# Weights of the input projection converted to bf16 by GpSimd's loads instead of by VectorE

## The edit

The staging tiles and VectorE's casts of the first stage are gone. GpSimd issues the loads, from float32 in memory into the bf16 tiles: fourteen in a row at its start, the first eight feature blocks one by one in chunks 6 to 13, and each later one after the features eight before it are through. There are eight feature weight tiles in place of three, and each load has a semaphore of its own (the feature tiles one each). SyncE keeps x and BM.

```diff
--- before.py
+++ after.py
@@ -75,7 +75,7 @@
     with contextlib.ExitStack() as st:
         sb = lambda name, shape, dtype: st.enter_context(nc.sbuf_tensor(name, shape, dtype))
         pt = lambda name, shape, dtype: st.enter_context(nc.psum_tensor(name, shape, dtype))
-        NW, NT = 3, 3
+        NT = 8
         NH = 8
         cb = sb("cb", [128, 1024], BF16)
         on0 = sb("on0", [128, 64], BF16)
@@ -90,7 +90,6 @@
         sq = sb("sq", [128, 8 * 512], BF16)
         Rl = sb("Rl", [128, 512], F32)
         R = sb("R", [128, 2, 512], F32)
-        wst = sb("wst", [128, NW, 8 * 128], F32)
         Wk = sb("Wk", [128, 8 * 512], BF16)
         Wv = sb("Wv", [128, 8 * 512], BF16)
         Wq = sb("Wq", [128, 8 * 512], BF16)
@@ -129,10 +128,10 @@
 
         ld_c, ld_sm, ld_bm = T.sem("ld_c"), T.sem("ld_sm"), T.sem("ld_bm")
         ld_xs = [T.sem("ld_xs%d" % i) for i in range(2)]
-        ld_w = [T.sem("ld_w%d" % i) for i in range(NW)]
+        ld_w = [T.sem("ld_w%d" % i) for i in range(14)]
+        ld_f = [T.sem("ld_f%d" % i) for i in range(NT)]
         cst_rdy, esk_rdy = T.sem("cst_rdy"), T.sem("esk_rdy")
         sq_rdy, psr_rdy, rl_rdy, r_rdy, xw_rdy, xwo_rdy = (T.sem(n) for n in ("sq_rdy", "psr_rdy", "rl_rdy", "r_rdy", "xw_rdy", "xwo_rdy"))
-        w_rdy = T.sem("w_rdy")
         grp_rdy, ev_dve, ev_act = T.sem("grp_rdy"), T.sem("ev_dve"), T.sem("ev_act")
         sq2_rdy, psn_rdy, exl_rdy, ex_rdy, nrm_rdy = (T.sem(n) for n in ("sq2_rdy", "psn_rdy", "exl_rdy", "ex_rdy", "nrm_rdy"))
         lg_rdy, lgs_rdy, p_rdy, od_rdy, pv_rdy, den_rdy, dnl_rdy, dnr_rdy, ob_rdy = (T.sem(n) for n in (
@@ -197,27 +196,13 @@
             return 256 if key[0] == "KB" else 512
 
         def sync_prog(e):
-            def load_w(i):
-                if i >= NW:
-                    e.wait_ge(w_rdy, i - NW + 1)
-                e.dma_start(out=kc_view(wst[:, i % NW, :], 8),
-                            in_=T.w_in.rearrange("(kc p) c -> p kc c", p=128)[:, :, wcols[i]:wcols[i] + 128]).then_inc(ld_w[i % NW], 16)
-
             def load_x(c):
                 e.wait_ge(xw_rdy, c - 1)
                 e.dma_start(out=cview(xs, c), in_=T.hT.rearrange("(kc p) t -> p kc t", p=128)[:, :, tok0[c]:tok0[c] + ntok[c]]).then_inc(ld_xs[c % 2], 16)
-            for i in range(4):
-                load_w(i)
-            for i in range(4, 8):
-                load_w(i)
             load_x(2)
-            for i in range(8, 14):
-                load_w(i)
             e.dma_start(out=BM[:], in_=T.biasM.rearrange("p (i c) -> p i c", i=2)).then_inc(ld_bm, 16)
             for c in range(3, NC):
                 load_x(c)
-            for i in range(14, len(wcols)):
-                load_w(i)
 
             for i in range(4):
                 e.wait_ge(st_k[i], 16 * NC)
@@ -231,7 +216,25 @@
                 e.wait_ge(ob_rdy, k + 1)
                 e.dma_start(out=T.ob_d[:, :, k * 128:(k + 1) * 128].rearrange("i p t -> p i t"),
                             in_=obo[:, k % 2, :].rearrange("p (i t) -> p i t", i=4)).then_inc(st_ob[k % 2], 16)
+
+            def load_w(i, dst, done):
+                e.dma_start(out=dst, in_=T.w_in.rearrange("(kc p) c -> p kc c", p=128)[:, :, wcols[i]:wcols[i] + 128]).then_inc(done, 16)
+
+            def load_f(f):
+                if f >= NT:
+                    e.wait_ge(grp_rdy, grp[("F", f - NT, 3)] + 1)
+                load_w(W_F + f, wtv[f % NT], ld_f[f % NT])
+            for i in range(4):
+                load_w(i, Wkv[:, :, i * 128:(i + 1) * 128], ld_w[i])
+            for i in range(4):
+                load_w(4 + i, Wvv[:, :, i * 128:(i + 1) * 128], ld_w[4 + i])
+            load_w(W_B, Wkbv, ld_w[W_B])
+            load_w(W_B + 1, Wvbv, ld_w[W_B + 1])
+            for i in range(4):
+                load_w(W_Q + i, Wqv[:, :, i * 128:(i + 1) * 128], ld_w[W_Q + i])
             for c in range(NC):
+                if 6 <= c < 6 + NT:
+                    load_f(c - 6)
                 if c >= 1:
 
                     e.wait_ge(xw_rdy, c + 1)
@@ -252,6 +255,8 @@
                     e.dma_start(out=feats[f][1][:, tq * 512:(tq + 1) * 512], in_=fo[:, tq, :]).then_inc(st_fo[tq], 16)
                 if f < 4:
                     out_unit(12 + f)
+                if f + NT < NF:
+                    load_f(f + NT)
 
         def pe_prog(e):
             def ps_free(g):
@@ -316,7 +321,7 @@
                 e.wait_ge(xw_rdy, c + 1)
                 for pp in range(4):
                     if c == 0:
-                        e.wait_ge(w_rdy, pp + 1)
+                        e.wait_ge(ld_w[pp], 16)
                     group(("K", c, pp), n, [(Wkv[:, kc, pp * 128:(pp + 1) * 128], xv[:, kc, :]) for kc in range(8)])
                     if pp == 0 and late is not None:
                         headnorm(late)
@@ -329,14 +334,16 @@
                         logits(k, 1)
                 for bl in range(n // 128):
                     if c == 0:
-                        e.wait_ge(w_rdy, 8)
+                        for i in range(4, 8):
+                            e.wait_ge(ld_w[i], 16)
                     group(("V", c, bl), 512, [(xv[:, kc, bl * 128:(bl + 1) * 128], Wvv[:, kc, :]) for kc in range(8)])
                     if bl in (1, 2) and k is not None:
                         values(k, bl - 1)
                 if c == 0:
                     continue
                 if c == 1:
-                    e.wait_ge(w_rdy, W_Q)
+                    e.wait_ge(ld_w[W_B], 16)
+                    e.wait_ge(ld_w[W_B + 1], 16)
                 group(("KB", c), 256, [(Wkbv[:, kc, :], xv[:, kc, 256:512]) for kc in range(8)])
                 g = grp[("VB", c)]
                 ps_free(g)
@@ -347,7 +354,8 @@
                 if c % 4 == 0:
                     tq = c // 4 - 1
                     if c == 4:
-                        e.wait_ge(w_rdy, W_F)
+                        for i in range(4):
+                            e.wait_ge(ld_w[W_Q + i], 16)
                     e.wait_ge(xwo_rdy, c)
                     for i in range(4):
                         group(("QB", tq, i), 512, [(Wqv[:, kc, i * 128:(i + 1) * 128], xwov[:, kc, tq * 512:(tq + 1) * 512]) for kc in range(8)])
@@ -355,7 +363,7 @@
                             headnorm(("QB", tq, i - 1))
                     late = ("QB", tq, 3)
             for f in range(NF):
-                e.wait_ge(w_rdy, W_F + f + 1)
+                e.wait_ge(ld_f[f % NT], 16 * (f // NT + 1))
                 for tq in range(4):
                     group(("F", f, tq), 512, [(wtv[f % NT][:, kc, :], xwov[:, kc, tq * 512:(tq + 1) * 512]) for kc in range(8)])
                     if late is not None:
@@ -370,15 +378,6 @@
                         values(11 + f, tq)
 
         def dve_prog(e):
-            def cast_w(i, dst):
-                e.wait_ge(ld_w[i % NW], 16 * (i // NW + 1))
-                e.tensor_copy(out=dst, in_=kc_view(wst[:, i % NW, :], 8)).then_inc(w_rdy, 1)
-
-            def cast_f(f):
-                if f >= NT:
-                    e.wait_ge(grp_rdy, grp[("F", f - NT, 3)] + 1)
-                cast_w(W_F + f, wtv[f % NT])
-
             def norm_x(c, kcs):
                 n = ntok[c]
                 xsv, xv = cview(xs, c), cview(xw, c)
@@ -447,11 +446,7 @@
             e.memset(epsb[:], EPS).then_inc(cst_rdy, 1)
             e.wait_ge(ld_sm, 16 * 4)
             e.tensor_scalar(out=gq8[:], in0=gt[:, 0:1], scalar1=0.125, scalar2=None, op0=ALU.mult).then_inc(cst_rdy, 1)
-            for i in range(4):
-                cast_w(i, Wkv[:, :, i * 128:(i + 1) * 128])
             norm_x(0, range(8))
-            for i in range(4):
-                cast_w(4 + i, Wvv[:, :, i * 128:(i + 1) * 128])
             for c in range(NC):
                 k = unit_of(c)
                 keys_out(c, 0)
@@ -472,10 +467,6 @@
                     add_bias(k, 1)
                     denominator(k)
                 if c == 0:
-                    cast_w(W_B, Wkbv)
-                    cast_w(W_B + 1, Wvbv)
-                    for i in range(4):
-                        cast_w(W_Q + i, Wqv[:, :, i * 128:(i + 1) * 128])
                     e.wait_ge(cst_rdy, 2)
                     e.wait_ge(esk_rdy, 1)
                     e.wait_ge(ld_bm, 16)
@@ -499,11 +490,7 @@
                     for i in range(1, 4):
                         norm_first(("QB", c // 4 - 1, i))
                         q_last(c // 4 - 1, i - 1)
-            cast_f(0)
-            cast_f(1)
             for f in range(NF):
-                if f + 2 < NF:
-                    cast_f(f + 2)
                 if f < 5:
                     for tq in range(4):
                         key = ("F", f, tq)
```

## The computation

```python
def _layer(x, norm_w, w_in, q_gain, k_gain, sinks, w_branch, w_out, rel_bias):
    b, lp, _ = x.shape
    xn = _rmsnorm(x, norm_w)
    proj = jnp.einsum('bld,dp->blp', xn, w_in)
    qa, ka, va, za, qbq, kbk, vbv, zb, gates = jnp.split(proj, SPLIT_POINTS, axis=-1)
    oa = _merge_heads(_stick_breaking(_heads(qa, SB_HEADS), _heads(ka, SB_HEADS),
                                      _heads(va, SB_HEADS))).astype(x.dtype)
    ob = _merge_heads(_sliding_window_gqa(_heads(qbq, SW_HEADS), _heads(kbk, SW_KV_HEADS),
                                          _heads(vbv, SW_KV_HEADS), q_gain, k_gain,
                                          sinks, rel_bias)).astype(x.dtype)
    branches = jnp.stack([oa * jax.nn.silu(za), ob * jax.nn.silu(zb)], axis=2)
    y = jnp.einsum('blgc,gcd->blgd', branches, w_branch)
    g = jax.nn.sigmoid(gates.reshape(b, lp, N_BRANCH, D_MODEL))
    merged = jnp.sum(g * y, axis=2)
    return x + jnp.einsum('bld,de->ble', merged, w_out)
```

## The kernel as it stood

| | |
|---|---|
| time, median of 3 runs | 2098.39 us (2095.3 to 2148.4) |
| the profiled execution | 2091.95 us, span 2089.5 us on core 5 |
| cores in it | 2076.7 to 2089.5 us, granted clock 0.934 to 0.941 |
| busy shares | TensorE 84%, ScalarE 67%, VectorE 27%, GpSimd 12% |
| feature loop's matmuls | 466.5 to 686.8 us |
| load of a weight block, SyncE's queue | 42 of 512 KB, 5.0 us to landing (4.3 to 16.5) |
| load of an x chunk, SyncE's queue | 15 of 2048 KB, 12.0 us to landing |
| store of K, GpSimd's queue | 64 of 128 KB, 2.0 us to landing |
| cast of a feature weight block, VectorE | 28, 694 ns each |

### Its profile

One profiled execution on the slowest core, in us unless ns is written; L12 is line 12 of the kernel. 1 busy time (PEld: TensorE's weight loads), 2 busy tenths in 40 slices (PEclk: granted clock), 3 DMA queues, 4 the chain that ended last, 5 costly groups with the idle time before them and its releaser, 6 DMA issues. The chain is left out here.

```text
span 2089.5 us, 37650 instructions; the slowest of 8 cores (2076.7 to 2089.5 us)
## 1 busy us (share of the span) xinstructions
PE 1759.0 (84%) x14064; PEld 732.5 (35%) x14064; DVE 555.0 (27%) x822; ACT 1395.3 (67%) x1673; POOL 240.6 (12%) x325
## 2 busy tenths in 40 slices
PE   2898888888999488898988989899899899893597
PEld 1343333333444133333333333334333333332243
DVE  3454455545110020211121120302201202111354
ACT  2354545433333388999989999999999999991000
POOL 0222222212333000000000000000000000000453
PEclk9999999999999678999999999999999999997699
DMA  8633333313443411212221221313212213114982
GB/s 221 207 126 127 118 129 121 119 54 108 146 147 116 153 49 49 89 50 77 74 90 42 75 64 56 95 37 109 79 36 79 74 37 102 44 36 149 294 302 87
DMA packets 160044, 217.80 MB, mean 104 GB/s; under 512 B 12704, under 2 KB 120224, under 8 KB 159744
## 3 DMA queue, kind: packets, MB, share of 16 engines
q1 hardware_dynamic: 141856, 168.18, 26.9%
q0 software_dynamic: 13104, 35.93, 4.8%
q10 hardware_dynamic: 4912, 11.30, 1.5%
HBM read 171.07 MB, written 44.30 MB: 103 GB/s over the span
## 5 line engine op out<-in xcount | busy, mean ns | idle before, releaser
L786 PE MATMUL b_Z<-b_QT,b_KT 64*128 64x256 bf16 (+1 forms) x4736 | 445.2, 278 | 143.1 <-ACT b_LW L977 77.8
L977 ACT ACTIVATE b_LW<-b_Z 128x1024 bf16<-128x1024 f32 (+1 forms) x592 | 533.1, 996 | 46.0 <-PE b_Z L786 22.3
L984 ACT ACTIVATE b_LW<-b_Z 128x1024 bf16<-128x1024 f32 (+1 forms) x592 | 533.8, 975 | 31.7 <-PE b_Z L835 16.7
L786 PEld LDWEIGHTS b_Z<-b_QT,b_KT 64*128 64x128 bf16 x4736 | 159.5, 95 | 395.6 <-issue 380.6
L824 PE MATMUL b_Z<-b_LW,b_cb 128*128 128x512 bf16 (+1 forms) x1184 | 296.2, 371 | 0.0
L933 DVE CAST b_CS<-b_Z 128x512 bf16<-128x512 f32 (+1 forms) x147 | 93.2, 634 | 509.5 <-PE b_Z L815 509.5
L69 PE MATMUL ps<-xwo,wt 128*128 128x512 bf16 x896 | 202.2, 387 | 12.1 <-ACT fo L627 5.5
L855 PE MATMUL b_Z<-b_LW,b_V 128*64 128x256 bf16 (+1 forms) x2368 | 189.0, 288 | 3.1 <-ACT b_LW L984 2.3
L69 PE MATMUL ps<-xw,Wk 128*128 128x512 bf16 (+1 forms) x544 | 128.6, 389 | 22.3 <-DVE xw L395 11.2
L935 DVE TENSOR_TENSOR b_CS<-b_Z,b_base 128x512 bf16<-128x512 f32 x134 | 92.7, 692 | 200.3 <-PE b_Z L815 200.3
L771 POOL DMA_DIRECT2D oa_d<-b_oo x8 | 6.0, 752 | 1209.5 <-DVE b_oo L957 952.8
(11 more groups left out here) (86 smaller groups left out, 1260.2 us busy)
## 6 DMA issues: line engine op xcount, KB each, us to landing
b_KT<-kt_d SPq DMA_DIRECT2D x69, 512.0 KB, 4.9
b_V<-v_d SPq DMA_DIRECT2D x69, 512.0 KB, 4.0
xs<-hT SPq DMA_DIRECT2D x15, 2048.0 KB, 12.0
wst<-w_in SPq DMA_DIRECT2D x42, 512.0 KB, 5.0
v_d<-vo POOLq DMA_DIRECT2D x65, 128.0 KB, 5.7
kt_d<-kto POOLq DMA_DIRECT2D x64, 128.0 KB, 2.0
g_d<-fo POOLq DMA_DIRECT2D x64, 128.0 KB, 2.0
f_gg<-g_d SPq DMA_DIRECT2D x4, 2048.0 KB, 16.6
```

Of the source, the lines that this page charges most:

```text
L786: ins = e.matmul(z[:, c0 + lo:c0 + 256], lhsT=KT[rh * 64:(rh + 1) * 64, slot, pp * 512 + j * 128:pp * 512 + (j + 1) * 128], rhs=QT[rh * 64 ...
L977: e.activation(out=cols(LW[:, s % RS, x * 1024:(x + 1) * 1024], 2, half), in_=cols(first_pass_bank(x), 2, half), func=AF.Softplus).then_in ...
L984: e.activation(out=cols(LW[:, s % RS, x * 1024:(x + 1) * 1024], 2, half), in_=cols(second_pass_banks(s)[:, x * 1024:(x + 1) * 1024], 2, ha ...
```

## Timing with the edit

New time over old: 1.0026, so close to no change.

| | before | after |
|---|---|---|
| time, median of 20 runs | 2095.26 us | 2100.94 us |
| ratio, 95% interval | 1 | 1.0026 (1.0016 to 1.0036) |
| profiled launch, span of the slowest core | 2089.5 us (core 5) | 2096.8 us (core 4) |

What follows compares the result with a forecast made beforehand. The prediction took the start as bound by transfers (DMA engines 0.89 busy at 240 GB/s) and the two later stages as only shifting. It summed 2098.4 + 3 at the start - 5 in the feature loop = 2096 us, range 2082 to 2120.

Steps and rivals of the forecast that it cites:

- The step on the start: First 70 us: BM's wait goes, but K stores queue behind fourteen loads until near 65 us; loss of about 3 us.
- the 5 us of gain in the loop: Feature loop, 466 to 687 us: the 28 casts of 0.69 us go and TensorE waits less; 5 us gained.
- the slack of four groups: Feature loop: a store may queue 5 us behind a weight load; its buffer is wanted only after four groups of about 3 us.
- the strongest way to a slower time: First weights: converting loads at half rate hold TensorE some 30 us longer, 2126 us; slower by over 2% had chance 0.06.

## Review

### Why the prediction was wrong

The prediction took 3 us as lost at the start and 5 us as gained in the feature loop, and gave 2096 us against 2098.4, a small gain. The kernel became 0.26% slower (2100.94 against 2095.26 us, interval 0.16 to 0.36%). That is inside the stated range of 2082 to 2120 us, but on the other side of the kernel before. "The start" below ends with the first matmul of chunk 1 on the small K weights, and "mean" is the mean of the eight cores in one profiled launch.

**The main cause.** The first fourteen weight loads, moved to GpSimd's queue, come later where they are wanted and hold back the stores behind them. With only these fourteen moved, and the feature weights left with SyncE and VectorE, the kernel was 0.51% slower (0.37 to 0.64%); with only these put back it was at 1.0002 of the kernel before. The start took 4.7 us longer after the change (79.2 against 74.5 us, mean), out of 6.3 us in the whole span.

**The step on the start was right in one of its two waits.** It said that the K stores of chunk 0 would stand in GpSimd's queue behind the fourteen loads and hold VectorE until near 65 us, in place of the bias table's 61.85 us. The trace has VectorE's first eviction of chunk 1 at 65.12 us, released by that store, and on the mean of the cores at 66.1 us. The store had been issued at 23.5 us and landed 0.2 us after the last of the loads ahead of it.

**It missed the other wait.** SyncE, rid of the weights, asked for x chunk 2 and the bias table at 21.3 and 21.8 us. They moved 3 MB from 22 to 40 us beside the weights, and the V weights, asked for by 8.8 us, released TensorE only at 56.2 us. TensorE stood 16.7 us for them (mean). With x chunk 2 and the table held until the V weights were in, this wait was 0.5 us. The old kernel's program order had made SyncE ask for the V weights first; the change removed the order with the casts.

**The two waits lie side by side**, so neither alone explains the start. With the first removed, it went from 79.2 to 75.6 us. With the six loads that are not wanted yet put behind the stores of chunk 0 as well, it went to 67.5 us, 7.0 us below the kernel before. The time was then 0.9991 of it (0.9980 to 1.0001), which is not clear of noise. The Trainium skill, "DMA: Bandwidth & Descriptors", section "Queues, rings and completion order", says that each transfer engine takes the queues in turn, a packet at a time. The trace agrees in that both queues moved at once; its records, 4331 in GpSimd's queue against 1160 in SyncE's, show that a turn is not one record.

**The step that failed outright is the 5 us of gain in the loop.** It was taken from three waits of TensorE: 3.3 us for a cast, 3.3 us for VectorE's eviction and 5.5 us for ScalarE's. Only the first went with the casts: from the last matmul on the Q weights to the first of the loop took 4.7 us before and 1.2 us after (mean). But the loop itself grew from 220.8 to 224.0 us. With the feature weights back on SyncE and VectorE it took 220.7 us, and with the feature half changed alone 224.4 us. Counted from the end of the Q matmuls, the first eviction of the loop came 4.5 us earlier than before, that of the fifth block 3.0 us, that of the sixth 0.4 us and the last eviction 0.2 us (means): the gain at the loop's front was gone after five blocks.

**The error behind it was to take the waits for evictions as the casts' cost, and a store as issued when its tile is ready.** VectorE was late before the change because it waited for a feature store itself, 5.83 us just before TensorE's 3.3. These stores were late because GpSimd's program first waits for branch B's output: in the second block the first tile's store was issued 8.3 us after its eviction, and landed 5.0 us later, and VectorE waited 5.4 us for it (means). So the slack of four groups, some 12 us, that the prediction set against 5 us of queue was used up already. After the change the issue of the weight load comes on top: 9.1 us to the issue, 4.5 us to the landing. The stores do not land later behind a load than beside one, but they start later, and in the fifth block, where few loads had been in flight, the landing too went from 2.7 to 4.8 us. The waits of VectorE and ScalarE for stores grew from 13.9 to 17.4 us, TensorE's for evictions from 10.7 to 13.4 us (means); the loop grew by 3.2 us. Where GpSimd has no such wait, from the ninth block on, the first store behind a load took 4.0 us to land (mean) and no eviction waited for one: there the slack held.

**The converting load was not slow.** The prediction named it as the strongest way to a slower time. In the loop a block took 5.0 us to land, against 4.6 us before (means), and at the start, with no x beside it, 4.5 MB were read in 18 us.

**What stays open.** The gap between the stages became 2.3 us shorter after the change and the rest 2.3 us longer; no run here explains either. No run moved the loads within GpSimd's queue, so how the 3.2 us of the loop divide between the load's issue, its place ahead of the stores and its traffic is read from the traces and not tested. Nor was the second wait of the start removed alone.

### What to carry to other kernels

When staging tiles go away, the order that they forced on the transfers goes too: list what every queue will now ask for, and when, and hold back what is wanted later. Stores whose buffers are soon written again should not stand behind loads that nobody waits for yet; here moving six loads and one wait was worth 11.7 us at the start. Before a wait for an eviction is counted as a gain, ask what the evicting engine waits for. Before a delay of a store is called harmless, read from the rows when the store is issued, and not only when its tile is ready: the program that issues it may be waiting for something else.

### What the runs showed of the hardware

A load from GpSimd that turns float32 into bf16 is recorded by what it writes: 256 KB for a block of 512 KB read, and 206.80 MB for the kernel where 217.80 stood before, with the reads from memory unchanged at 171.07 MB. So GB/s in this view fall while the transfer engines stay full. With x chunk 2 and the bias table held back until the V weights were in, core 7's GpSimd queue alone had a share of 137.1% of the sixteen engines' span while it read 250 GB/s: a share in these rows is time of records that overlap, and 63.3% of it was no sign of a queue with room to spare.

GpSimd's queue kept its order at the start: a K store of 32 KB, issued 10 us after the last of fourteen loads, landed 41.5 us later, 0.2 us behind that load. In the feature loop, stores of 128 KB took 2.4 us to land with no weight loads, 4.1 us with loads in SyncE's queue and 3.7 us with loads in their own (means of the first four blocks).
